# Decode attention some 20 units earlier with pages two at a time, and a ring of twelve weight slots

## The edit

- The decode scores start at unit 52 of "rest" and no longer at 71, with two pages after each even unit (52, 54, ... 66); the new tokens' scores follow after unit 68, the exponentials at 69, the turned probabilities at 71 to 79, and the value pages from unit 80 on, two after every second unit, so that eight are done before the GLU and eight in it.
- The first four gathers stand 12 tokens earlier in GpSimd's scan (ahead of token 48 and not of 60). The next ones still stand behind the whole scan.
- The prepared queries and masks are made at gate unit 2 and not at 5. The turned probabilities get another place, and the value pages the slots 0, 1, 4, 5, 6, 7.
- The weights get two more raw slots, over the prompt's probabilities and selectors, from unit 30 of "rest" on: twelve, and eleven from the FFN on.
- The new tokens' values are multiplied after unit 6 of the state-space output and not after 12.

The arithmetic is the same. Cut to its core (semaphores and PSUM banks follow suit; the bodies of moved functions are shown once):

```diff
-RAW_SLOTS = (0, 1, 2, 3, 4, 5, 6, 7), (3, 0, 1, 2), (0, 1, 2, 3, 10, 11, 12, 13, 8, 9)
+RING_AT = 30
+RING_12 = (14, 15, 0, 1, 2, 3, 10, 11, 12, 13, 8, 9)
+FFN_AT = (U_FFN - U_REST - RING_AT) % len(RING_12)
+LATE_RING = tuple(n for n in RING_12[FFN_AT:] + RING_12[:FFN_AT] if n != 14)
+RAW_SLOTS = (0, 1, 2, 3, 4, 5, 6, 7), (3, 0, 1, 2), (0, 1, 2, 3, 10, 11, 12, 13, 8, 9), \
+    RING_12, LATE_RING
 HI_SLOTS = (0, 1, 2, 3), (0, 1), (0, 1, 4, 5)
...
 XO_STEP = 30
-RAW_PHASES = u_win(HS_STEP), U_REST
+RAW_PHASES = u_win(HS_STEP), U_REST, U_REST + RING_AT, U_FFN
 HI_PHASES = u_win(XO_STEP) + 1, U_REST
...
 Z_COL = 300
-CQ_STEP = 6
+PREP_STEP, CQ_STEP = 2, 6
 NEAR_STEP = 19
...
 PAIR_STEP, PAIR_EACH, PAIR_TURN = 7, 4, 4
-DEC_STEP = N_REST - N_PAGES - 1
+DEC_STEP = 52
 Y_STEP = REST_ORDER.index(("x", UD - 1)) + 2
-PROB_STEP = 2
+NEW_AT, EXP_AT, PROB_AT, PROB_EACH = 16, 17, 19, 2
+VAL_AT = 28
+GLU_BANK, VAL_BANK = 6, 4
 V_NEW_STEP = 3
...
 K_RING, V_RING = 4, 6
-VAL_STEP = 12
+V_PAGES = (0, 1, 4, 5, 6, 7)
+VAL_STEP = 6
 TURN_AT = 4
...
-    slot = [i % K_RING for i in range(N_PAGES)] + [i % V_RING for i in range(N_PAGES)]
+    slot = [i % K_RING for i in range(N_PAGES)] + [V_PAGES[i % V_RING] for i in range(N_PAGES)]
     before = [max((j for j in range(i) if slot[j] == slot[i]), default=None) for i in range(2 * N_PAGES)]
-    return slot, before, [slot[:i + 1].count(slot[i]) for i in range(2 * N_PAGES)]
+    signal = [s if s < V_RING else s - K_RING for s in slot]
+    return slot, before, signal, [signal[:i + 1].count(signal[i]) for i in range(2 * N_PAGES)]
...
-    prob_d = at("prob_d", [P, N_PAGES, ROWS], F32, o_v + 8192)
+    prob_d = at("prob_d", [P, N_PAGES, ROWS], F32, o_past_ring + 2 * SLOT)
     in_st = Area(o_ws, o_ws + 2048)
...
     raw_at = [o_ring + i * SLOT for i in range(ring_r)] + [o_hs + i * SLOT for i in range(4)] \
-        + [o_u, o_u + SLOT] + [o_ring_x + i * SLOT for i in range(4)]
+        + [o_u, o_u + SLOT] + [o_ring_x + i * SLOT for i in range(4)] \
+        + [o_prob, o_bs]
     hi_at = [o_ring + (ring_r + i) * SLOT for i in range(ring_h)] + [o_xo, o_xo + SLOT, o_hi_x, o_hi_x + SLOT]
...
     w_hi = [at(f"w_hi{i}", [P, UNIT], F32R, o) for i, o in enumerate(hi_at)]
-    over_b, in_window = raw_at[8:10], raw_at[10:] + hi_at[4:]
+    over_prompt = raw_at[14:]
+    over_b, in_window = raw_at[8:10], raw_at[10:14] + hi_at[4:]
     raw_slot, raw_before = slots(RAW_SLOTS, RAW_PHASES)
...
-    page_slot, page_before, page_times = page_ring()
+    page_slot, page_before, page_signal, page_times = page_ring()
...
             eng.wait_ge(s_bu, KH)
+        elif offset in over_prompt:
+            eng.wait_ge(s_ptl, HEADS // 2)
         elif offset in in_window:
...
             for x, t in [(h_run[:, :, :], 0)] + [(hs[:, :, :, t - 1], t) for t in range(1, OWN_P)]:
-                if t == OWN_P - 4:
+                if t == OWN_P - 16:
...
-            for i in range(K_RING + 2, N_PAGES + K_RING):
+            for i in range(K_RING + 2, N_PAGES + 2):
                 gather(i)
             pool.wait_ge(s_used, u_rest("x", UD - 1) + 1)
-            for i in range(N_PAGES + K_RING, N_PAGES + V_RING):
-                gather(i)
-            for i in range(N_PAGES + V_RING, 2 * N_PAGES):
+            for i in range(N_PAGES + 2, 2 * N_PAGES):
                 gather(i)
...
                     act.activation(y1_hi[:, :, :], y1[:, :, :], ACT.Copy).then_inc(s_y1h, 1)
+                if i == DEC_STEP + EXP_AT:
+                    act.wait_ge(s_dmax, 1)
+                    act.activation(scores[:, :], scores[:, :], ACT.Exp, bias=dec_stat[:, 1:2], accum_out=dec_sum[:, 0:1])
+                    act.activation(new_sc[:, 1, :], new_sc[:, 0, :], ACT.Exp, bias=dec_stat[:, 1:2],
+                                   accum_out=dec_sum[:, 1:2]).then_inc(s_dex, 1)
+                b, at_b = divmod(i - DEC_STEP - PROB_AT, PROB_EACH)
+                if at_b == 0 and 0 <= b < DEC_GROUPS:
+                    act.wait_ge(s_dtr, b + 1)
+                    act.activation(prob_d[:, 4 * b:4 * b + 4, :].rearrange("p a n -> p (a n)"), ps[:, DEC_BANK, :],
+                                   ACT.Copy).then_inc(s_dpc, 1)
+                if at_b == 0 and b == DEC_GROUPS:
+                    act.wait_ge(s_dtr, b + 1)
+                    act.activation(new_pt[:, :], ps[0:DEC_SEQ, DEC_BANK, 0:ROWS], ACT.Copy).then_inc(s_npt, 1)
                 if kind != "gate":
...
                               stop=False, skip_group_check=True).then_inc(s_d4u, 1)
-                pe.wait_ge(s_page[page_slot[p]], 16 * page_times[p])
+                pe.wait_ge(s_page[page_signal[p]], 16 * page_times[p])
                 for h in range(HEADS):
...
-                out = ps[:, 4, 0:DEC_SEQ]
+                out = ps[:, DEC_BANK, 0:DEC_SEQ]
+                pe.wait_ge(s_dev, DEC_GROUPS)
                 pe.matmul(out, sel_s[:, :], neg_cum[:, SEQ:T], start=True, stop=False, skip_group_check=True)
...
                     r = slice(32 * (h % 4), 32 * (h % 4) + 32)
-                    mm = pe.matmul(ps[r, 4, 0:DEC_SEQ], qz[:, h, :], k_new[:, h, :], start=False, stop=h >= HEADS - 4,
+                    mm = pe.matmul(ps[r, DEC_BANK, 0:DEC_SEQ], qz[:, h, :], k_new[:, h, :], start=False, stop=h >= HEADS - 4,
                                    skip_group_check=True)
...
+            def decode_values(p):
+                i = N_PAGES + p
+                if p < N_PAGES:
+                    pe.wait_ge(s_dpc, p // 4 + 1)
+                    pe.wait_ge(s_page[page_signal[i]], 16 * page_times[i])
+                for h in range(HEADS):
+                    r, cols = slice(32 * (h % 4), 32 * (h % 4) + 32), slice(h * P, (h + 1) * P)
+                    stationary, values = (prob_d[:, p, r], page[page_slot[i]][:, cols]) if p < N_PAGES else \
+                        (new_pt[:, r], v_new[:, cols])
+                    mm = pe.matmul(ps[r, VAL_BANK, (h // 4) * P:(h // 4 + 1) * P], stationary, values, start=p == 0 and h < 4,
+                                   stop=p == N_PAGES, skip_group_check=True)
+                mm.then_inc(s_pgu if p < N_PAGES else s_pv, 1)
+            def turn_probs(b):
+                if b:
+                    pe.wait_ge(s_dpc, b)
+                else:
+                    pe.wait_ge(s_dex, 1)
+                if b == DEC_GROUPS:
+                    pe.transpose(ps[0:DEC_SEQ, DEC_BANK, 0:ROWS], new_sc[:, 1, :], ident[:, :]).then_inc(s_dtr, 1)
+                    return
+                for p in range(4):
+                    mm = pe.transpose(ps[:, DEC_BANK, p * P:(p + 1) * P], scores[:, (4 * b + p) * P:(4 * b + p + 1) * P],
+                                      ident[:, :])
+                mm.then_inc(s_dtr, 1)
...
                         sum_y(t)
-                if 0 <= i - DEC_STEP < N_PAGES:
-                    decode_scores(i - DEC_STEP)
-            new_scores()
+                at_i = i - DEC_STEP
+                if 0 <= at_i < N_PAGES and at_i % 2 == 0:
+                    decode_scores(at_i)
+                    decode_scores(at_i + 1)
+                if at_i == NEW_AT:
+                    new_scores()
+                b, at_b = divmod(at_i - PROB_AT, PROB_EACH)
+                if at_b == 0 and 0 <= b <= DEC_GROUPS:
+                    turn_probs(b)
+                if at_i >= VAL_AT and at_i % 2 == 0:
+                    decode_values(at_i - VAL_AT)
+                    decode_values(at_i - VAL_AT + 1)
+            first_value = (N_REST - DEC_STEP - VAL_AT + 1) // 2 * 2
...
             pe.wait_ge(s_y1l, 1)
-            def decode_values(p):
...
-                    pe.wait_ge(s_dpc, max(p // 4 + 1, DEC_GROUPS - 1))
...
                 if j == 0:
-                    pe.wait_ge(s_vl, KD)
+                    pe.wait_ge(s_yal, len(V_BANKS))
                 product(pe, U_GLU + n, t, tiles(y1_hi), tiles(y1_lo), j, UH)
...
                     glu_turn(0)
-                if n >= PROB_STEP + DEC_GROUPS:
-                    if n == PROB_STEP + DEC_GROUPS:
-                        pe.wait_ge(s_npt, 1)
-                    decode_values(n - PROB_STEP - DEC_GROUPS)
-                b = n - PROB_STEP
-                if 0 <= b < DEC_GROUPS:
-                    if b == 0:
-                        pe.wait_ge(s_dex, 1)
-                        pe.wait_ge(s_dev, DEC_GROUPS)
-                        pe.wait_ge(s_yal, len(V_BANKS))
-                        pe.wait_ge(s_gate, N_GATES)
-                        pe.transpose(ps[0:DEC_SEQ, 5, 0:ROWS], new_sc[:, 1, :], ident[:, :])
-                    elif b >= 2:
-                        pe.wait_ge(s_dpc, b - 1)
-                    for p in range(4):
-                        mm = pe.transpose(ps[:, 2 + b % 2, p * P:(p + 1) * P],
-                                          scores[:, (4 * b + p) * P:(4 * b + p + 1) * P], ident[:, :])
-                    mm.then_inc(s_dtr, 1)
-            decode_values(2)
+                if n % 2 == 0 and first_value + n < N_PAGES:
```

(84 more changed lines are left out.)

3 lines of the change are left out of this document (removed).

## What the kernel has to compute

```python
def fox_sample(q, k, v, logf, k_past, v_past, logf_past):
    ...
    s_past = (jnp.einsum('bqhd,bkhd->bhqk', q, k_past).astype(jnp.float32) * scale
              + r_past[:, :, None, :] + c_new[:, :, :, None])
    s_new = (jnp.einsum('bqhd,bkhd->bhqk', q, k).astype(jnp.float32) * scale
             + c_new[:, :, :, None] - c_new[:, :, None, :])
    ...
    p = jax.nn.softmax(jnp.concatenate([s_past, s_new], axis=-1), axis=-1)
    out = (jnp.einsum('bhqk,bkhd->bqhd', p[..., :n_past].astype(v.dtype), v_past)
           + jnp.einsum('bhqk,bkhd->bqhd', p[..., n_past:].astype(v.dtype), v))
    return out.reshape(b, t, D_ATT)

def trunk_layer(...):
    ...
    merged = (jax.nn.sigmoid(gate_ssm) * (y_ssm @ w_br_ssm)
              + jax.nn.sigmoid(gate_att) * (y_att @ w_br_att))
    x = x + merged @ w_out
    xn = rms_norm(x, norm_ffn_g)
    x = x + (jax.nn.silu(xn @ w_ffn_gate) * (xn @ w_ffn_up)) @ w_ffn_down
```

## Baseline

| what | before |
|---|---|
| time, median of 3 (lowest, highest) | 1088.46 us (1084.61, 1137.36) |
| profiled execution: its time, its span | 1084.82 us, 1082.7 us |
| TensorE / VectorE / ScalarE / GpSimd busy | 94% / 73% / 58% / 29% |
| DMA: slices from 433 / 487 / 541 / 568 us | 220 / 257 / 342 / 312 GB/s |
| DMA: slices from 595 to 1056 us | 321 to 341 GB/s |
| chain that ended last | PE 51%, DMA 26%, DVE 14%, ACT 6% |
| first product of the attention branch's output weights | 589.58 us |
| a page's products on TensorE (16) | 0.64 us |

### Profiler output for the unedited kernel

One profiled execution on the slowest core, in us unless ns is written; L12 is line 12 of the kernel. 1 busy time (PEld: TensorE's weight loads), 2 busy tenths in 40 slices (PEclk: granted clock), 3 DMA queues, 4 the chain that ended last, 5 costly groups with the idle time before them and its releaser, 6 DMA issues.

```text
span 1082.7 us, 15624 instructions; the slowest of 8 cores (1074.6 to 1082.8 us)
## 1 busy us (share of the span) xinstructions
PE 1017.3 (94%) x5978; PEld 680.3 (63%) x5978; DVE 794.3 (73%) x1005; ACT 622.9 (58%) x776; POOL 312.3 (29%) x507
## 2 busy tenths in 40 slices
PE   6989999999889999989887998999999999999998
PEld 4769999999635778756644564554444544444444
DVE  5986666785669756645655987888887878878776
ACT  6633333442547544534664777776667767767665
POOL 2592344217699888822240000000000000000000
PEclk9999999999969999989999999999999999999999
DMA  9555223012478666688999999999999999999996
GB/s 277 185 178 184 79 66 111 21 42 87 147 258 260 207 226 217 220 292 257 309 342 312 321 328 341 326 338 331 328 339 324 339 328 330 337 329 335 334 326 242
DMA packets 79769, 274.79 MB, mean 254 GB/s; under 512 B 10172, under 2 KB 10340, under 8 KB 78988
## 3 DMA queue, kind: packets, MB, share of 16 engines
q1 hardware_dynamic: 74384, 255.59, 71.4%
q0 software_dynamic: 5168, 17.94, 5.2%
q10 hardware_dynamic: 144, 0.28, 0.1%
HBM read 272.59 MB, written 1.18 MB: 253 GB/s over the span
## 4 chain that ended last, share of the span: by engine, by line
PE 51%; DMA 26%; DVE 14%; ACT 6%; issue 3%; SPq 0%; ACTq 0%; DVEq 0%
PE ps L522 15%; DMA w_raw<-w_up 13%; DMA w_raw<-w_down 9%; PE ps L512 8%; DVE w_lo L498 7%; PE ps L508 7%; PE ps L509 6%; ACT w_hi L483 4%; DMA page<-cache_v,idx 2%; PE ps L1490 1%; PE ps L1491 1%; PE ps L1495 1%; DMA x_raw<-x_t 1%; PE ps L1308 1%; PE ps L1520 1%
## 5 line engine op out<-in xcount | busy, mean ns | idle before, releaser
L498 DVE TENSOR_TENSOR w_lo<-w_raw,w_hi 128x1024 fp32r<-128x1024 f32 x464 | 571.3, 1246 | 181.1 <-ACT w_hi L483 176.2
L483 ACT ACTIVATE w_hi<-w_raw 128x1024 fp32r<-128x1024 f32 x464 | 487.0, 1058 | 292.3 <-PE ps L522 78.1
L508 PE MATMUL ps<-w_hi,x_hi 128*68 128x512 f32 x352 | 140.1, 398 | 3.0 <-ACT w_hi L483 2.2
L509 PE MATMUL ps<-w_hi,x_lo 128*68 128x512 f32 x352 | 138.5, 393 | 0.0
L512 PE MATMUL ps<-w_lo,x_hi 128*68 128x512 f32 x352 | 115.0, 408 | 5.9 <-DVE w_lo L498 1.9
L522 PE MATMUL ps<-xn_hi,w_hi 128*128 128x258 f32 x512 | 109.4, 296 | 10.1 <-ACT xn_hi L947 10.1
L522 PE MATMUL ps<-xn_lo,w_hi 128*128 128x258 f32 x512 | 105.9, 289 | 0.4 <-DVE xn_lo L1829 0.2
L522 PEld LDWEIGHTS ps<-xn_hi,w_hi 128*128 128x128 f32 x512 | 82.4, 195 | 13.4 <-issue 11.0
L522 PEld LDWEIGHTS ps<-xn_lo,w_hi 128*128 128x128 f32 x512 | 81.5, 194 | 1.2 <-DVE xn_lo L1829 1.2
L512 PEld LDWEIGHTS ps<-w_lo,x_hi 128*68 128x68 f32 x352 | 40.8, 138 | 63.1 <-DVE w_lo L498 50.4
L508 PEld LDWEIGHTS ps<-w_hi,x_hi 128*68 128x68 f32 x352 | 48.5, 138 | 46.5 <-ACT w_hi L483 14.8
(11 more groups left out here) (400 smaller groups left out, 1488.8 us busy)
## 6 DMA issues: line engine op xcount, KB each, us to landing
w_raw<-w_up SPq DMA_DIRECT2D x176, 512.0 KB, 12.4
w_raw<-w_down SPq DMA_DIRECT2D x88, 512.0 KB, 12.5
w_raw<-w_gate SPq DMA_DIRECT2D x64, 512.0 KB, 5.3
w_raw<-w_kvu SPq DMA_DIRECT2D x48, 512.0 KB, 4.6
w_raw<-w_out SPq DMA_DIRECT2D x32, 512.0 KB, 8.2
w_raw<-w_q SPq DMA_DIRECT2D x16, 512.0 KB, 5.9
w_raw<-w_br_ssm SPq DMA_DIRECT2D x16, 512.0 KB, 10.1
w_raw<-w_br_att SPq DMA_DIRECT2D x16, 512.0 KB, 6.6
```

The source lines that it names most:

```text
L483: act.activation(w_hi[hi_slot[n]][:, :], w_raw[s][:, :], ACT.Copy).then_inc(s_hi, 1)
L498: eng.tensor_tensor(w_lo[s][:, :], w_raw[s][:, :], w_hi[hi_slot[n]][:, :].bitcast(F32), ALU.subtract)\
L508: pe.matmul(out, hi(KU * j + kt), whi[:, cols], start=j == 0 and kt == 0, stop=False)
L509: pe.matmul(out, lo(KU * j + kt), whi[:, cols], start=False, stop=False)
```

## A guess before measuring

TensorE, fed in order by weights, pages and splits, was the limit, with DMA full from about 600 us. 38 us lost against 42 gained, some 5 more from filled slots: 1077 us against 1084.8 to 1088.5, range 1060 to 1095.

## Measured

The kernel now needs 3.0% more time.

| | before | after |
|---|---|---|
| median (lowest, highest) | 1096.36 us (1084.61, 1137.36), 4 runs | 1118.82 us (1116.86, 1121.62), 4 runs |
| ratio | | 1.030, 95% interval 1.027 to 1.033 |
| profiled execution, slowest core's span | 1082.8 us | 1114.8 us |
| median span of cores 0 to 3 | 1075.7 us | 1109.7 us |
| TensorE / VectorE / ScalarE / GpSimd busy | 94 / 73 / 58 / 29% | 92 / 71 / 56 / 28% |

In some executions, whatever the kernel, the cores of one die run at a lower clock and end later: the ratios leave these out (here 1104.26 and 1137.36 us; the other two of the kernel before have a median of 1086.5 us), and where a chip showed it in nearly all executions, only the other die (cores 0 to 3) is compared.

What follows compares the result with a forecast made beforehand.

Steps and rivals of the forecast that it cites:

- The waits at units 52 and 56 cost 38 us: Gate and value stage: TensorE waits for late page gathers, some 15 us at unit 52 and some 23 more at 56.
- 25 us leave the last group of units: Last gate and value units, with all key pages: 62 us against some 37 without pages; 10 move, about 15 come back.
- The 62 us that the prediction read: Time before the change, 458.7 to about 520.7 us, for what it called the last 17 gate and value units.
- the 37 us beside them: Time the prediction gave for the same kind of gate and value units without key pages.
- The pages' work only moves: Key-page products, 0.64 us each and 10 us in all, leave the last gate and value units and are not gained.
- 24 us come back between unit 87 and the attention branch's weights: 520.7 to 589.6 us: 69 us for 24 units and 16 value pages become about 45, half the pages already done.
- 8 us by twelve slots and fuller slots: Weight loads: two more slots save 3 us, and slots filling during TensorE's wait save some 5 more.
- The 5 us for slots that fill while TensorE waits: Weight loads: the wait for pages lets the twelve slots fill, some 5 us better.
- The way to the other side that the prediction named: Scan stays slow, value pages delay unit pairs: 15 to 25 us lost, 1100 us; slower by over 2% had chance 0.09.

## Afterwards

### Why the prediction was wrong

The main cause of the measured outcome: TensorE stood still for key pages that GpSimd gathered too late. The first four gathers stood ahead of token 48 of the state-space scan and were issued from 426.3 us on; those of pages 4 and later stood behind the whole scan, which ended at 456.8 us. TensorE wanted the first pages at 418 us and the fifth at 447, waited 13.4 us for the first and 16.7 us for the fifth and sixth, and needed 42 us more than before from unit 52 to unit 57. With nothing changed but the tokens of the scan ahead of which the pages are gathered, cores 0 to 3 took 1080.1 us in the median, against 1109.9 with the change as it is; the kernel before had 1077.4 on the chip of the former.

By the Trainium skill, page "PSUM — Partial Sum Buffer", section "Engine vs sequencer instructions", GpSimd's queue is strictly first in, first out. The trace agrees: the slot of the fifth page was free at about 432 us, when TensorE had multiplied the first page, and its gather was issued at 457.6 us, 0.8 us behind the scan's last instruction.

Point by point:

- **The waits at units 52 and 56 cost 38 us: right in kind, 5 to 7 us too large.** The prediction had 15 and 23; the stretch from unit 52 to 57 grew by 42 us on one pair of cores and 44 on the other. Only 31 to 33 of them are idle time; on core 4 the rest is 5.3 us of page products and 2.0 of decay products (one for each four key pages, it puts the decay into their scores), which now lie there, and 3.6 us by which the other products grew, with a granted clock of 0.70 in 417 to 474 us. That it is one cause and not two showed when the first four gathers alone were moved earlier: the first wait went, the second grew from 16.7 to 33.6 us, and the kernel took 1118.0 us.
- **25 us leave the last group of units, 10 as page work that moves and 15 as gain, since the group was slow because of its key pages: this step failed, and it turned a forecast gain into a loss.** The last 16 units took 65.9 us before and 62.5 after: 3.4 less (1.3 on another core). The pages' products (10.0 us) and their decay products (4.6) did leave. But the change puts the turned probabilities (3.0 us) and eight value pages (4.9) into the same units, and TensorE's idle time there rose from 5.2 to 10.4 us: 2.7 us of waiting for the exponentials, 4.7 instead of 2.2 for the gate's sigmoid, 3.0 without a named cause. The prediction put all of this at nothing in the last group, though it counted the value pages' move as a gain behind it. It also took for a gain what goes with the scores wherever they lie, the decay products and the wait for their single bank (1.9 us). Nor were the pages' loads what made the group slow: with the key pages neither gathered nor multiplied in the kernel before, only a small product standing for each, the last 16 units still took 64.4 us and the kernel 1086.2 us instead of 1088.1, while the DMA engines' share in the stretch fell from 0.81 to 0.46. (The 62 us that the prediction read span 15 units, 72 to 86, and not 17; so do the 37 us beside them.)
- **The pages' work only moves: half right.** It moved, and decay products and waits moved with it. Units 57 to 71 grew by 10 to 11 us; on core 4 these are 5.3 us of page products, 2.0 of decay products, 2.3 more of idle time, most of it the wait until VectorE has emptied the single bank of scores (1.9 us), 0.5 for the new tokens' scores and 1.0 in the products of the weights. They grew by 9 us even with the key pages left out of the changed kernel: 3.2 of the products that stood for the pages, 2.4 of decay products, 1.4 of idle time, 0.5 of new scores and 1.5 in the products of the weights.
- **24 us come back between unit 87 and the attention branch's weights: right in kind, too large.** 67.1 us before, 48.5 after, and 64.2 to 49.1 on another core: 15 to 19. 5.1 us of the expected 24 are a new wait: the GLU's first product now waits for the prompt's attention outputs (ya_lo), which before it did only two units later.
- **8 us by twelve slots and fuller slots: right within the spread, with one part untested.** The prediction had 3 us for the two slots; with ten slots the changed kernel took 1125.7 us against 1118.8 with twelve: 7. The 5 us for slots that fill while TensorE waits were not measured by themselves. Behind the attention branch's first weights 5.4 us came back on one pair of cores and nothing (0.4 lost) on the other.

So the forecast for units 52 to 71 was 48 us lost (38 of waiting and 10 of page work), and 53 came (54 on the other pair of cores). For the last group it was 25 us gained, and 3 came (1); up to the attention branch's weights 24, and 19 came (15); behind them 8, and 5 came (0). With a start that differed by 5.9 us for the first pair, its last product came 31.8 us later. Of the 41 us between forecast and outcome 22 are the last group's. The way to the other side that the prediction named (the scan stays slow, pairs of value pages hold up their units) wasn't it: the scan did speed up to 1.43 us a token while TensorE stood still, and a pair of units with two value pages took 5.1 to 5.2 us, where a pair without pages takes 4.0 to 4.5: some 2 to 5 us for all four pairs, not 15 to 25.

What stays open: what the key pages' products cost in the last group of the kernel before, since the products that stood for them took most of their time; why the wait for the gate's sigmoid grew from 2.2 to 4.7 us; and the 3.0 us of idle time without a named cause. No run had the early scores and the pages in time together with a last group relieved of these waits, so whether the change can win over 2% is not shown. What the runs showed is a kernel within 3 us of the one before, and 11 us less when its key pages are left out as well (1069.4 against 1080.1 us).

### What to carry to other kernels

Before work on one engine is moved earlier, look at where its data are issued: an engine that issues transfers in the middle of its own computation sets the earliest time for them, and pulling only the first few forward moves the wait to the next one. Put a gather ahead of the piece of work during which its slot becomes free, and let the issuing engine wait, if it has slack. And write down for each stretch what comes into it as well as what leaves it, the waits too: here 14.6 us of work left the last group, 7.9 us of other work and 5.2 us of waiting came in, and the group was 3.4 us shorter. When work is left out to find its cost, look at what stands in its place: a stand-in that takes two thirds of the time cannot tell what the work costs, only that its loads and its waits are not the cause.

### What the runs showed of the hardware

An instruction of the scan on GpSimd took three times as long when VectorE subtracted beside it. Timelines of the kernel after, GpSimd first, then VectorE:

```profile
442.58 0.52 POOL L877 TENSOR_TENSOR h_prod<-hs,coef 128x128 f32<-128x128 f32 x1
...
444.02 1.52 POOL L877 TENSOR_TENSOR h_prod<-hs,coef 128x128 f32<-128x128 f32 x1
```

```profile
443.94 1.23 DVE L512 TENSOR_TENSOR w_lo<-w_raw,w_hi 128x1024 fp32r<-128x1024 f32 x1 [0.26 <-ACT w_hi L497]
```

The same instruction took 0.52 us alone and 1.52 us when it began 0.08 us behind a subtraction of VectorE: it ended 0.37 us after it, so it seems to have stood still for the 1.15 us that were left of it. This fits that the scan sped up once TensorE, and so VectorE, had nothing to do, and that it ended hardly sooner when the first wait was taken away. The Trainium skill, page "SBUF — State Buffer", section "Who interferes with whom", calls the port pair that the two engines share an exclusive lock, and says that a VectorE instruction with two inputs in SBUF contends with a GpSimd instruction that reads SBUF. The trace agrees, with 1.52 us against 0.52. With one of VectorE's two inputs in PSUM nothing of the kind is seen in the same trace: beside such a subtraction (from 442.99 us on, 0.69 us long), the scan's other two instructions took 0.32 and 0.36 us, as they do alone.

The second is what short waits can cost TensorE beyond themselves. With the pages gathered as soon as their slots were free, TensorE idled for 0.9, 0.7 and 1.0 us ahead of unit 57, with decay and page products between, and the next products ran like this (timeline of core 3):

```profile
432.74 0.63 PE L1505 MATMUL ps<-pt_hi,w_hi 128*128 128x512 f32 x1
...
433.59 0.63 PE L1505 MATMUL ps<-pt_hi,w_hi 128*128 128x512 f32 x1
...
436.63 0.39 PE L1505 MATMUL ps<-pt_hi,w_hi 128*128 128x512 f32 x1
```

0.63 us is the product at the lower of its two clock levels (1.2 GHz), 0.39 at the higher (2.4 GHz). The granted clock was 1.00 in 420 to 424 us and 0.98 in 424 to 426 (the first of the idle times ends at 425.85), 0.50 in 426 to 436 and 0.98 in 436 to 440. Unit 57, with what stands ahead of it, took 14.6 us there against 5.6 in the kernel before: 2.7 us of idle time, 4.2 of decay and page products (2.4 at the higher level) and 7.7 of its own products instead of 5.6. So some 4 us are the lower clock's. A wait of that length need not do it: in the changed kernel without key pages the decay products behind a wait of 1.0 us took 1.1 us, as at the higher level, and those behind a wait of 2.1 us took 1.5.
